# Hybrid attention/SSM/mixture-of-experts block: router's first choices in one pass, slot bases summed on TensorE, x1's low part wholly on VectorE, output projection waiting by half weight pieces

### What does this kernel compute?

```python
h   = rmsnorm(x, g_norm_mix);  q, k, v, u = split(h @ w_in)
a   = sliding_window_attention(q, k, v)            # 16 heads, window 128
s   = s5_mixer(u)                                  # diagonal SSM, GELU, half-GLU
x   = x + concat(rmsnorm(a), rmsnorm(s)) @ w_out   # "x1"; 256 tokens x 2048
h   = rmsnorm(x, g_norm_ffn)
# hierarchical MoE: 4 groups x 8 experts, D_FF 512
g_idx  = argmax(softmax(h @ w_router_group + b))   # one group of a token
e_sel  = (h @ w_router_expert + b)[g_idx]          # its 8 experts
top_vals, top_idx = top_k(e_sel, 2)
top_w  = softmax(top_vals) * g_probs[g_idx]
x   = x + sum over the 2 experts of top_w * (silu(h @ w_gate) * (h @ w_up)) @ w_down
out = rmsnorm(x, g_final)
```

### Which lines change?

- The group and the first choice of all four groups' experts are found together: the group logits are padded to a fifth row of eight, and one pass of five operations finds the first maximum of every row. A second pass finds the next expert of each group. The group's one-hot then picks from both.
- VectorE sums, by one scan along a partition, the one-hots that stand before each expert; TensorE sums that over the tokens on top of the rank in the expert, in PSUM, so that the slot (now counted from T on, as are the two iotas that it is compared with) comes from PSUM ready. The counts go to another bank and are read later.
- The last quarter of x1's low part is made by VectorE in two halves, one before the last projection result and one beside the slot sums; ScalarE rounds the high part in two halves too.
- In the output projection TensorE waits for each half of a weight piece.
- Softmax inputs of the router are made after the selection matrix; the broadcast of the slots and its copy stand after the transposes of expert 0. The fillers write bank 1, and the second set is one instead of two.

```diff
...
@@ -262,33 +262,30 @@
 
 
         rs = lambda o, shape: view(rt + o, shape)
-        lg = rs(0, [TB, NG + NE])
+        lg = rs(0, [TB, EG + NE])
         iota_s = view(R2 + 2048, [SLOTS])
         rev_iota = small("rev_iota", [NE])
         iota_e = small("iota_e", [NE])
 
 
-        gl_exp = rs(72, [TB, NG])
-        m_diff = rs(80, [TB, 1])
-        g_one = rs(84, [TB, NG])
-        g_max = rs(92, [TB, 1])
-        e_sel = rs(96, [TB, EG])
-        k_one = [rs(112 + 16 * k, [TB, EG]) for k in range(2)]
-        m_top = rs(144, [TB, 2])
-        t_a, t_b = rs(148, [TB, NG]), rs(160, [TB, EG])
+        gl_exp = rs(80, [TB, NG])
+        m_diff = rs(88, [TB, 1])
+        m_first, at_first = (rs(90 + 10 * k, [TB, NG + 1]) for k in range(2))
+        m_next, at_next = (rs(110 + 8 * k, [TB, NG]) for k in range(2))
+        before_sum = rs(128, [NE])
+        equal, first_one = (rs(640 + 80 * k, [TB, EG + NE]) for k in range(2))
+        others, next_equal, next_one = (rs(800 + 64 * k, [TB, NE]) for k in range(3))
+        upto, before = rs(384, [TB, NE]), rs(640, [TB, NE])
         g_p = rs(176, [TB, 1])
         w_top = rs(180, [2, TB])
         one32 = [rs(192 + 64 * k, [TB, NE]) for k in range(2)]
         one32_both = rs(192, [2, TB, NE])
         picked = rs(512, [2, TB, NE])
         both = rs(320, [TB, NE])
-        slot_e = rs(380, [TB, NE])
         slot_t = ssm_params[:, 800:804].rearrange("p (k b) -> p k b", k=2)
         rank_t = rs(452, [2, TB])
-        first_of = rs(444, [TB, 1])
         big, big2 = (ssm_params[:, 816 + 256 * k:1072 + 256 * k].rearrange("p (m e) -> p m e", m=XMAX) for k in range(2))
         nxt, xcum = ssm_params[:, 768:800], view(keep + 320, [NE])
-        prod4 = rs(320, [TB, EG, NG])
         rowf = view(keep + 296, [3, XMAX])
         iota_e2 = view(keep + 264, [NE])
         tri = view(keep + 136, [P])
@@ -501,18 +498,15 @@
             link(pool.memset(tri[:, :], 1.0))
             pool.affine_select(out=tri[:, :], in_=tri[:, :], compare_op=ALU.is_gt, fill=0.0, base=0,
                                pattern=[[1, P]], channel_multiplier=-1).then_inc(const_ready, 1)
-            pool.iota(iota_s[:, :], pattern=[[1, SLOTS]], base=0, channel_multiplier=0,
+            pool.iota(iota_s[:, :], pattern=[[1, SLOTS]], base=T, channel_multiplier=0,
                       allow_small_or_imprecise_dtypes=True).then_inc(iotas, 1)
             pool.wait_ge(iotas, 2)
             for half in range(2):
-                pool.iota(row_in[64 * half:64 * half + 64, :], pattern=[[0, 1]], base=0, channel_multiplier=1,
+                pool.iota(row_in[64 * half:64 * half + 64, :], pattern=[[0, 1]], base=T, channel_multiplier=1,
                           allow_small_or_imprecise_dtypes=True).then_inc(iotas, 1)
             pool.wait_ge(iotas, 4)
             pool.wait_ge(consumed, NPRE)
             pool.memset(h_sorted[:, :, SLOTS:PADDED], 0.0).then_inc(zeroed, 1)
-            pool.wait_ge(x1_hi_ready, N_X)
-            last_cols = slice(XC * (N_X - 1), D)
-            pool.tensor_tensor(x1_lo[:, :, last_cols], x1[:, :, last_cols], x1_hi[:, :, last_cols], ALU.subtract).then_inc(x1_lo_last, 1)
             pool.wait_ge(router_mm, N_X)
             pool.wait_ge(zeroed, 1)
             pool.memset(gated_h[0:64, :], 0.0).then_inc(zeroed, 1)
@@ -770,13 +764,16 @@
                     if n < N_X - 1:
                         row_squares(n)
                     else:
-                        for b in range(TB):
-                            row_square(n, b)
-                            last_columns_out(b)
+                        row_square(n, 0)
+                        last_columns_out(0)
+                        nc_s.copy(x1_hi[:, 0, cols], x1[:, 0, cols]).then_inc(x1_hi_ready, 1)
+                        row_square(n, 1)
+                        last_columns_out(1)
                         sc.wait_ge(x1_rt, 1)
                         nc_s.activation(stat[:, 20:22], stat[:, 18:20], ACT.Sqrt).then_inc(x1_sq, 1)
-                    nc_s.copy(x1_hi[:, :, cols], x1[:, :, cols]).then_inc(x1_hi_ready, 1)
+                        nc_s.copy(x1_hi[:, 1, cols], x1[:, 1, cols]).then_inc(x1_hi_ready, 1)
                     if n < N_X - 1:
+                        nc_s.copy(x1_hi[:, :, cols], x1[:, :, cols]).then_inc(x1_hi_ready, 1)
                         columns_out(n)
             sc.wait_ge(eexp, 1)
             nc_s.activation(gl_exp[:, :, :], gl_exp[:, :, :], ACT.Exp).then_inc(gexp, 1)
@@ -1139,6 +1136,11 @@
                 v.wait_ge(x1_hi_ready, n + 1)
                 TT(x1_lo[:, :, cols], x1[:, :, cols], x1_hi[:, :, cols], ALU.subtract).then_inc(x1_lo_ready, 1)
 
+            def last_x1_rest(b):
+                cols = slice(XC * (N_X - 1), D)
+                v.wait_ge(x1_hi_ready, N_X + b)
+                TT(x1_lo[:, b, cols], x1[:, b, cols], x1_hi[:, b, cols], ALU.subtract).then_inc(x1_lo_ready, 1)
+
             for k in range(N_OUT):
                 n = k % N_X
                 if k == N_X:
@@ -1149,6 +1151,7 @@
                     else:
                         if k == N_OUT - 1:
                             last_columns_out(0)
+                            last_x1_rest(0)
                         v.wait_ge(consumed, N_WIN + N_GLU + k + 1)
                     xs = x1[:, b, XC * n:XC * (n + 1)]
                     at_rs = 12 + TB * (k // N_X) + b
@@ -1161,6 +1164,7 @@
                     x1_rest(n)
             last_columns_out(1)
             v.wait_ge(x1_sq, TB * N_X)
+            link(nv.memset(lg[:, :, 0:EG - NG], NEG))
             link(nv.tensor_reduce(stat[:, 16:18], tok_sq[:, :, :], AX, ALU.add))
             TS(stat[:, 18:20], stat[:, 16:18], 1.0 / D, EPS, ALU.mult, ALU.add).then_inc(x1_rt, 1)
             v.wait_ge(x1_sq, TB * N_X + 1)
@@ -1168,43 +1172,50 @@
 
             v.wait_ge(router_mm, N_X)
             for b in range(TB):
-                link(STT(lg[:, b, :], psum[:, 6 + b, 0:36], stat[:, 22 + b:23 + b], b_rt[:, :], ALU.mult, ALU.add))
-
-            def first_max(dst, src, m, tmp, n):
-
+                link(STT(lg[:, b, EG - NG:], psum[:, 6 + b, 0:36], stat[:, 22 + b:23 + b], b_rt[:, :], ALU.mult, ALU.add))
+
+            rows_of = lambda m: m.rearrange("p b (r e) -> p (b r) e", e=EG)
+            flat_of = lambda m: m.rearrange("p b r -> p (b r)")
+
+            def first_max(dst, src, m, at, tmp):
+                n = src.shape[1]
+                back = bcast(rev_iota[:, 0:EG], 1, n)
                 link(nv.tensor_reduce(m, src, AX, ALU.max))
-                link(TT(tmp, src, bcast(m, 2, n), ALU.is_equal))
-                r = bcast(rev_iota[:, 0:n], 1, TB)
-                link(TT(tmp, tmp, r, ALU.mult))
-                link(nv.tensor_reduce(first_of[:, :, 0], tmp, AX, ALU.max))
-                link(TT(dst, r, bcast(first_of[:, :, 0], 2, n), ALU.is_equal))
-
-            first_max(g_one[:, :, :], lg[:, :, 0:NG], g_max[:, :, 0], t_a[:, :, :], NG)
-            link(TT(prod4.rearrange("p b e g -> p b g e"), lg[:, :, NG:].rearrange("p b (g e) -> p b g e", g=NG),
-                    bcast(g_one[:, :, :], 3, EG), ALU.mult))
-            link(nv.tensor_reduce(e_sel[:, :, :], prod4[:, :, :, :], AX, ALU.add))
-            first_max(k_one[0][:, :, :], e_sel[:, :, :], m_top[:, :, 0], t_b[:, :, :], EG)
-            link(STT(e_sel[:, :, :], k_one[0][:, :, :], NEG, e_sel[:, :, :], ALU.mult, ALU.add))
-            first_max(k_one[1][:, :, :], e_sel[:, :, :], m_top[:, :, 1], t_b[:, :, :], EG)
-            for k in range(2):
-                link(TT(one32[k].rearrange("p b (g e) -> p b g e", g=NG), bcast(g_one[:, :, :], 3, EG),
-                        bcast(k_one[k][:, :, :], 2, NG), ALU.mult))
+                link(TT(tmp, src, bcast(m, 2, EG), ALU.is_equal))
+                link(TT(tmp, tmp, back, ALU.mult))
+                link(nv.tensor_reduce(at, tmp, AX, ALU.max))
+                link(TT(dst, back, bcast(at, 2, EG), ALU.is_equal))
+
+            first_max(rows_of(first_one), rows_of(lg), flat_of(m_first), flat_of(at_first), rows_of(equal))
+            link(STT(others[:, :, :], first_one[:, :, EG:], NEG, lg[:, :, EG:], ALU.mult, ALU.add))
+            first_max(rows_of(next_one), rows_of(others), flat_of(m_next), flat_of(at_next), rows_of(next_equal))
+            g_one = first_one[:, :, EG - NG:EG]
+            for k, ones_of in enumerate((first_one[:, :, EG:], next_one[:, :, :])):
+                link(TT(one32[k].rearrange("p b (g e) -> p b g e", g=NG), bcast(g_one, 3, EG),
+                        ones_of.rearrange("p b (g e) -> p b g e", g=NG), ALU.mult))
             TT(both[:, :, :], one32[0][:, :, :], one32[1][:, :, :], ALU.add).then_inc(onehot_ready, 1)
-            link(TT(gl_exp[:, :, :], lg[:, :, 0:NG], bcast(g_max[:, :, 0], 2, NG), ALU.subtract))
-            TT(m_diff[:, :, 0], m_top[:, :, 1], m_top[:, :, 0], ALU.subtract).then_inc(eexp, 1)
-
-            v.wait_ge(count_mm, 1)
+            v.wait_ge(onehot_ready, 1)
```

(78 more changed lines are left out.)

### What does the profiler show before the change?

How to read it: one execution, slowest core, us unless ns; L and a number is a source line. 1 busy time by engine, 2 the same in 40 slices (tenths; PEclk the granted TensorE clock), 3 DMA queues, 4 the chain that set the end, 5 groups by cost and what they waited for, 6 DMA issues and landing times.

```text
span 1309.7 us, 15348 instructions
## 1 busy us (share of the span) xinstructions
PE 1202.6 (92%) x5788; PEld 625.7 (48%) x5788; DVE 485.0 (37%) x830; ACT 268.5 (21%) x490; POOL 88.7 (7%) x94
## 2 busy tenths in 40 slices
PE   8999999999899988989988998998988898998985
PEld 7899887788753333333333333333333333333332
DVE  6985356654622222322222222322222222322224
ACT  5756455434320000000000000000000000000003
POOL 3320001100100000000000000000000000000001
PEclk9999999999998999989999999999999999999998
DMA  8423634655579999999999999999999999999993
GB/s 280 144 85 86 121 116 161 226 208 204 229 321 409 419 430 426 430 426 430 427 430 427 429 428 429 428 429 428 428 428 429 428 429 429 428 430 426 430 419 159
DMA packets 64331, 454.28 MB, mean 347 GB/s; under 512 B 5643, under 2 KB 26412, under 8 KB 38828
## 3 DMA queue, kind: packets, MB, share of 16 engines
q1 hardware_dynamic: 63148, 452.88, 84.8%
q10 hardware_dynamic: 1152, 0.98, 0.2%
HBM read 451.35 MB, written 2.49 MB: 347 GB/s over the span
## 4 chain that ended last, share of the span: by engine, by line
PE 49%; DMA 45%; DVE 2%; ACT 2%; issue 1%; SPq 1%; DVEq 0%; ACTq 0%; PEldq 0%
DMA ring_mem<-in_w_up 43%; PE psum L1683 19%; PE psum L1366 7%; PE psum L1706 2%; PE psum L1521 2%; PE psum L1569 2%; PE psum L1570 2%; PE psum L1571 2%; PE psum L1684 1%; PE psum L1646 1%; PE psum L1727 1%; DMA ring_mem<-in_w_in 1%; SPq L393 1%; PE psum L1361 1%; ACT arena L643 1%
## 5 line engine op out<-in xcount | busy, mean ns | idle before, releaser
L1683 PE MATMUL psum<-ring_mem,arena 128*64 128x512 f32 x976 | 447.8, 614 | 60.0 <-DMA ring_mem<-in_w_up 60.0
L1684 PE MATMUL psum<-ring_mem,arena 128*64 128x512 f32 x976 | 448.9, 615 | 0.0
L1683 PEld LDWEIGHTS psum<-ring_mem,arena 128*64 128x64 f32 x976 | 134.4, 141 | 346.4 <-issue 346.3
L1706 PE MATMUL psum<-ring_mem,arena 128*64 128x512 f32 x992 | 232.3, 623 | 0.5 <-issue 0.5
L1271 DVE SCALAR_TENSOR_TENSOR arena<-psum,arena 64x512 f32<-64x512 f32 x32 | 24.2, 757 | 471.9 <-ACT arena L792 471.7
L1277 DVE TENSOR_TENSOR arena<-psum,arena 128x512 f32<-128x512 f32 x248 | 151.2, 681 | 10.0 <-PE psum L1719 9.0
L1706 PEld LDWEIGHTS psum<-ring_mem,arena 128*64 128x64 f32 x992 | 71.7, 144 | 146.2 <-issue 145.5
L1684 PEld LDWEIGHTS psum<-ring_mem,arena 128*64 128x64 f32 x976 | 134.4, 141 | 0.0
L792 ACT ACTIVATE arena<-psum,arena 64x512 f32<-64x512 f32 x32 | 21.8, 682 | 496.5 <-PE psum L1684 482.6
L1285 DVE TENSOR_TENSOR y_lo<-psum,y_hi 128x512 fp32r<-128x512 f32 x64 | 41.3, 686 | 186.0 <-ACT y_hi L799 180.9
L1366 PE MATMUL psum<-arena,ring_mem 128*128 128x256 f32 x448 | 99.6, 381 | 0.0
(11 more groups left out here) (345 smaller groups left out, 1076.9 us busy)
## 6 DMA issues: line engine op xcount, KB each, us to landing
ring_mem<-in_w_down SPq DMA_DIRECT2D x64, 2048.0 KB, 18.1
ring_mem<-in_w_gate SPq DMA_DIRECT2D x61, 2048.0 KB, 16.1
ring_mem<-in_w_up SPq DMA_DIRECT2D x61, 2048.0 KB, 20.5
ring_mem<-in_w_in SPq DMA_DIRECT2D x8, 2048.0 KB, 9.5
ring_mem<-in_w_out SPq DMA_DIRECT2D x8, 2048.0 KB, 8.1
arena<-in_x SPq DMA_DIRECT2D x4, 1024.0 KB, 6.3
ring_mem<-in_w_glu SPq DMA_DIRECT2D x2, 2048.0 KB, 7.7
ring_mem<-in_w_gate SPq DMA_DIRECT2D x4, 1024.0 KB, 15.4
```

The lines of the kernel that those rows point to most:

```text
L1683: g = mm(psum[0:64, 0, :], rows[:, 8 * half + c, :], wg[:, c, :], start=st, stop=sp_)
L1684: u = mm(psum[64:128, 0, :], rows[:, 8 * half + c, :], wu[:, c, :], start=st, stop=sp_)
L1706: last = mm(psum[64 * (n % 2):64 * (n % 2) + 64, 2 + n // 2, :], hid[:, 2 * half + c, :], w[:, c, 512 * n:512 * n + 512], start=(half == 0 ...
```

### How fast was the old version?

| what | value |
|---|---|
| median of 3 runs | 1307.29 us (1306.53 to 1309.56) |
| the profiled execution's own time | 1311.77 us |
| its span in the trace | 1309.7 us |
| mean granted TensorE clock | 0.967 |
| busy: PE, DVE, ACT, POOL | 1202.6, 485.0, 268.5, 88.7 us |
| HBM read | 451.35 MB, 347 GB/s over the span |
| chain that ended last | PE 49%, DMA 45%, DVE 2%, ACT 2% |
| DMA, 345 to 350 / 350 to 355 / 355 to 360 / 360 to 365 us | 265 / 3 / 0 / 2 GB/s |
| DMA, slices of 32.7 us from 393 us on | 409, 419, 430, 426, 430, 426, 430 GB/s |
| granted clock, 340 to 345 us | 0.67 |

### What was expected?

The weight stream, standing still until the gather ends, was taken as the bound. Projection -1.7, router -2.8 and expert 0 +0.4 us summed to -4.1 us, so 1303.2 us, range 1300.6 to 1306.2.

### What happened to the run time?

New time over old: 0.9956, so close to no change.

The kernel after takes 1302.68 us (median of 8 runs, 1300.68 to 1306.52), the kernel before 1309.26 us in the same comparison (8 runs, 1306.53 to 1310.01). The ratio is 0.9956, with a 95% interval of 0.9945 to 0.9967: 5.8 us faster, 4.3 to 7.2. The profiled execution of after took 1302.42 us, that of before 1311.77 us. The spans of the two traces, 1300.5 and 1309.7 us, thus lie 9.2 us apart, more than the typical runs do.

What follows compares the result with a forecast made beforehand.

Steps and rivals of the forecast that it cites:

- The bound: Weight stream ahead of the experts: it stands still until the gather ends, so whatever brings the gather forward comes off the total.
- The projection: Output projection: TensorE's 1.7 us wait for the second weight piece goes, as the first half is there in time; about -1.7 us.
- The slow comparison: Router: a VectorE comparison of 8 columns took 1.78 us beside GpSimd's subtraction; with that gone from GpSimd, -1.6 us.
- Fewer selection steps: Router selection: some 18 small operations become some 14 somewhat wider ones; about -0.8 us.
- The slot sums: Router, one-hots' end to product with the slots: 2.36 us becomes about 1.5, -0.9 us; a late filler costs about 0.5 us.
- Expert 0: Slot broadcast and its copy now stand right before the down projection, where TensorE has no idle time; about +0.4 us.
- The rival: Clock, strongest way to slower: a 15.5 us gather doing a third at half clock costs 5 us more; chance of slower 0.06.

### Why was the prediction right, and where it was off?

The forecast was 4.1 us faster, 1303.2 us; measured were 5.8 us (4.3 to 7.2), 1302.68 us. The gain was thus sized 1.7 us too small. That the two times lie only 0.5 us apart is luck: the forecast started from 1307.29 us, and before took 1309.26 us in the comparison.

**The bound.** The claim was that the weight stream stands still until the gather has ended and that nothing behind it gives a delay back. That was right, and it is the main cause of the outcome: the gather ended 5.8 us earlier, counted from the first matmul of the output projection (124.5 us for 130.3), and the kernel became 5.8 us faster. Of the 5.8 us, 2.5 fell in the projection and 3.4 in the router. With twelve fillers more ahead of the gather (matmuls whose result nobody uses, 0.91 us each, 10.9 us in all) the kernel after became 9.6 to 9.8 us slower. In seven of the eight traces taken the span goes on for 938.6 to 940.4 us from the gather's end, wherever that lies between 361.6 and 373.4 us. The eighth is that of the kernel before.

**The projection, forecast at -1.7 us, was -2.5 us.** Here a term was mis-sized, and came as near as it did by two errors that partly cancel. The step was "TensorE's wait of 1.7 us for the second weight piece goes". It did not go but shrank from 1.65 to 0.89 us, so by 0.8 us: from the issue of the piece's transfer to its first use by ScalarE went 9.4 us and not 8.1. What the forecast left out was the clock. Behind the long wait TensorE had run at 1.2 GHz, seven matmuls 0.43 us apart where they are 0.227 us apart otherwise, and two at rates between, 1.6 us lost in all; behind the shorter wait it stayed at 2.4 GHz. With the waits by half pieces as the only change to the kernel before, the projection was 2.6 us shorter and the kernel 2.1 us faster (0.7 to 3.4). With the wait kept and seven matmuls put into it the projection was 1.7 us shorter, which is the clock's share by itself; that kernel as a whole was not measurably faster (0.8 us, from 2.5 us faster to 0.9 us slower), since a low stretch later on took 1.5 us of it back.

**The slow comparison, forecast at -1.6 us, was -1.6 us.** With only the subtraction moved from GpSimd to VectorE, the comparison took 0.17 us and not 1.78, the router 9.74 us and not 11.32, and the kernel was 1.8 us faster (0.5 to 3.3). In the trace of before one can see what was held up: a reduction with one operand ran beside the subtraction in 0.16 us, the next operation, with two operands in SBUF, took until the subtraction ended at 342.75 us, and one like it ran at full speed (0.17 us) beside a GpSimd memset. The Trainium skill, SBUF — State Buffer, section "SBUF: two separate sides", states that VectorE and GpSimd share a port pair that is an exclusive lock for a whole instruction, and that a VectorE operation with two SBUF inputs meets it only against a GpSimd operation that reads SBUF. The trace agrees in all three cases, with 1.78, 0.16 and 0.17 us.

**Fewer selection steps, forecast at -0.8 us, were about -0.9 us.** No run has this part alone. It is the difference of two: the router took 9.74 us with only the subtraction moved, and 8.83 us with the whole change but the slots still made from the counts; 0.93 us of it lies ahead of the one-hots. The forecast counted some 18 small operations that become 14; the trace of before has 21, that of after 14. Operations on 80 columns took 0.24 us and those on 8 or 16 took 0.16 to 0.18, so seven operations fewer were worth more than the extra width of the others cost.

**The slot sums, forecast at -0.9 us with 0.5 us given back to a late filler, were -0.9 us with nothing given back.** With the slots made from the counts again in the kernel after, the router was 0.88 us longer. The forecast let the filler matmuls ahead of the sums end at their old time, 345.28 us, which was that of fillers largely at 1.2 GHz (5.37 us). In the trace of after they ran at 2.4 GHz, took 3.68 us and ended 0.8 us before the one-hots. The kernel with the slots from the counts lost 2.6 us in all and not 0.9: TensorE was also idle for 2.13 us, and the gather behind it took 16.66 us and not 15.4, in part at the low clock; with four fillers more it took 15.63. So the earlier slots may be worth up to 1.2 us more; this rests on one trace of each.

**Expert 0, forecast at +0.4 us, was +0.3 us in its stage, and not seen in the total.** The stage took 20.16 us for 19.88: TensorE was idle for 0.78 us right before the down projection, waiting for the copy of the slots, and in before for 0.51 us. But this lies behind the restart of the stream, and from the gather's end on the four kernels with the new order took 938.6 to 939.4 us, those with the old one 939.8 us or more. Adding it to the sum was a small error.

**The rival**, a gather of which a third runs at half clock, at a price of 5 us, did not come in the kernel after, whose gather took 15.41 us. With the slots from the counts again it came, at a price of 1.3 us (16.66 us). So it was a real risk, and its absence is in part luck: in the run with twelve fillers more a low stretch began at 343 us, ahead of the added ones, behind the same instructions and an idle time of 0.98 us, where after had 0.97.

**What stays open.** The profiled execution of the kernel before had a low stretch in expert 1, which is in no other trace; from the gather's end on it was 2.5 to 4.3 us longer than the others, of which the gaps in its stream show 1.8 us. Its share in the measured medians is not known; the stages account for the measured 5.8 us without it. Nor is it settled what decides whether a low stretch comes; that it follows the wait is shown for the projection alone. With much the same idle of 0.97 to 0.98 us and small matmuls and fillers behind it, one run fell to the low level at 343 us and two did not until 430 us and later. In the router of before the order is even the other way round: the fillers behind an idle of 0.61 us ran at 0.67 of the clock from 340 to 345 us, where the same idle in the seven other traces was followed by full clock; and behind idle times of 1.77 and 1.27 us the clock stood at 1.00 from 345 to 370 us (a matmul of before with its idle time, and two stretches of 5 us with their granted clock, the third figure from the end):

```profile
347.05 0.41 PE L1633 MATMUL psum<-arena,ones 128*128 128x32 f32 x2 [1.77 <-DVE arena L1192]
345.00:350.00 5.00, 3.23 (x15) 1.79 (x14) 3.36 (x17) 0.30 (x2) 0.00 (x0) 1.00 0.62 265
350.00:355.00 5.00, 3.73 (x16) 3.61 (x16) 4.79 (x13) 0.00 (x0) 0.00 (x0) 1.00 0.01 3
```

### What carries over to other kernels?

Where a weight stream bounds the kernel and stands still once, find the event that restarts it: every microsecond on the chain to that event counts, here in full within the intervals, on whatever engine, and a part as small as one 8-column comparison that waits for another engine can be a quarter of what there is. Price a wait of TensorE by the wait and by the granted clock of the stretch behind it. A filler must be sized from its own measured duration at both clock levels, and must end before the work that it bridges to.

### What did the runs show of the hardware?

- A wait of 1.45 to 1.65 us in a dense stream of matmuls was followed, in both traces that have it unfilled, by about three microseconds at 1.2 GHz (granted 0.66 and 0.70 over 5 us); the waits of 0.35 to 0.89 us at the same place, in five traces, were not, nor was the filled one. The Trainium skill, TensorE: Matmul & The Clock Gate, section "HAM oscillation — how this bites in real kernels", tells of a matmul kernel in which the wait for each next tile makes the clock fall again. The trace agrees at this place: the matmuls ran 0.227 us apart before the wait of 1.65 us and 0.43 us apart from 1.1 us behind it on. It does not agree in the router of before, where idle times of 1.77 and 1.27 us were followed by a granted clock of 1.00.
- Six of the eight traces have a low stretch in the router or the gather, at different places: from 340 to 345 us in before, at 345 us with the half waits alone, from 345 to 352 us with the filled wait, from about 348 us with the subtraction moved, at 346 us with the slots from the counts, from 343 us with twelve fillers more. The kernel after has its first one after 430 us, where the stream bounds the time (431 GB/s in that stretch) and it cost nothing that shows.
- In three traces a comparison of 8 columns with two SBUF operands took 1.78 to 1.82 us beside a GpSimd subtraction of 2.35 us, and in one without that subtraction 0.17 us.
